# Token rows moved ahead in the level recursion, first pair of expert jobs ahead of the loop, roots on ScalarE from PSUM

**Profile.** One profiled execution on the slowest core, in us unless ns is written; L12 is line 12 of the kernel. 1 busy time (PEld: TensorE's weight loads), 2 busy tenths in 40 slices (PEclk: granted clock), 3 DMA queues, 4 the chain that ended last, 5 costly groups with the idle time before them and its releaser, 6 DMA issues.

```text
span 1907.6 us, 29358 instructions
## 1 busy us (share of the span) xinstructions
PE 1841.7 (97%) x11563; PEld 1519.1 (80%) x11563; DVE 1450.9 (76%) x1380; ACT 960.1 (50%) x845; POOL 102.8 (5%) x148
## 2 busy tenths in 40 slices
PE   7999999999999989997999999999999999999998
PEld 4878888788878678886888888888888888878886
DVE  5767667655545676455999999999999999989997
ACT  2131211444421312113777777777777777667775
POOL 0402211000011011000000000000000000000000
PEclk9999999999999999998999999999999999999999
DMA  9824467755264333233999998999989999889993
GB/s 379 276 96 160 159 217 241 261 191 177 87 234 142 111 123 134 91 132 123 336 372 369 368 369 305 365 365 373 368 304 355 375 369 373 306 324 367 369 370 142
DMA packets 220746, 504.59 MB, mean 265 GB/s; under 512 B 9904, under 2 KB 36784, under 8 KB 220544
## 3 DMA queue, kind: packets, MB, share of 16 engines
q1 hardware_dynamic: 208480, 460.65, 66.5%
q0 software_dynamic: 12192, 42.86, 6.6%
HBM read 502.43 MB, written 1.05 MB: 264 GB/s over the span
## 4 chain that ended last, share of the span: by engine, by line
PE 87%; DVE 8%; ACT 2%; issue 2%; DMA 1%; SPq 0%; DVEq 0%; ACTq 0%
PE ps L1707 26%; PE ps L2133 19%; PE ps L2135 19%; PE ps L2134 19%; DVE wide L1039 2%; DVE conv_y L1206 2%; PE ps L2339 1%; PE ps L2149 1%; DMA scr<-in_ada_w 1%; DVE w_lo L1421 1%; DVE scr L1017 1%; ACT w_hi L854 1%; DMA wide<-in_ada_w 0%; PE ps L2165 0%; PE ps L1987 0%
## 5 line engine op out<-in xcount | busy, mean ns | idle before, releaser
L1421 DVE TENSOR_TENSOR w_lo<-ring,w_hi 128x2048 fp32r<-128x2048 f32 x369 | 839.8, 2289 | 150.0 <-ACT w_hi L854 148.0
L854 ACT ACTIVATE w_hi<-ring 128x2048 fp32r<-128x2048 f32 x369 | 707.4, 1919 | 314.6 <-PE ps L2135 314.4
L2133 PE MATMUL ps<-w_hi,f_hi 128*128 128x512 f32 x1072 | 424.8, 396 | 13.7 <-issue 6.8
L2135 PE MATMUL ps<-w_hi,f_lo 128*128 128x512 f32 x1072 | 419.5, 391 | 0.0
L2134 PE MATMUL ps<-w_lo,f_hi 128*128 128x512 f32 x1072 | 419.0, 391 | 0.0
L1707 PE MATMUL ps<-h,ring 128*128 128x256 f32 x1392 | 324.4, 391 | 1.0 <-ACT h L708 0.7
L1707 PEld LDWEIGHTS ps<-h,ring 128*128 128x128 f32 x1392 | 268.0, 195 | 48.1 <-issue 8.2
L2133 PEld LDWEIGHTS ps<-w_hi,f_hi 128*128 128x128 f32 x1072 | 202.1, 188 | 58.3 <-issue 15.0
L2135 PEld LDWEIGHTS ps<-w_hi,f_lo 128*128 128x128 f32 x1072 | 202.0, 188 | 43.7
L2134 PEld LDWEIGHTS ps<-w_lo,f_hi 128*128 128x128 f32 x1072 | 202.5, 189 | 41.2
L2133 PE MATMUL ps<-w_hi,act_hi 128*128 128x512 f32 x536 | 216.0, 403 | 2.4 <-DVE w_lo L1421 1.5
(11 more groups left out here) (304 smaller groups left out, 1476.0 us busy)
## 6 DMA issues: line engine op xcount, KB each, us to landing
ring<-in_moe_w SPq DMA_DIRECT2D x336, 1024.0 KB, 7.1
ring<-in_w_in SPq DMA_DIRECT2D x20, 2048.0 KB, 9.7
wide<-in_ada_w POOLq DMA_DIRECT2D x80, 512.0 KB, 4.9
ring<-in_ffn_w SPq DMA_DIRECT2D x66, 512.0 KB, 4.5
ring<-in_w_o SPq DMA_DIRECT2D x4, 2048.0 KB, 11.2
scr<-in_ada_w SPq DMA_DIRECT2D x4, 1024.0 KB, 10.7
ring<-in_rwkv_proj SPq DMA_DIRECT2D x2, 2048.0 KB, 9.7
scr<-in_ada_w SPq DMA_DIRECT2D x4, 512.0 KB, 14.5
```

The costliest lines, as they stand in the source:

```text
L854: act.activation(w_hi[:, slot % N_SPLIT, :], pieces[:, slot, :], ACT.Identity).then_inc(hi_ready, 1)
L1421: dve.tensor_tensor(w_lo[:, slot % N_SPLIT, :], pieces[:, slot, :], w_hi[:, slot % N_SPLIT, :].bitcast(f32), ALU.subtract).then_inc(split_ ...
L2133: pe.matmul(dst, lh, rh, start=first, stop=False, skip_group_check=True)
L2135: return pe.matmul(dst, ll, rh, start=False, stop=last, skip_group_check=True)
```

**Starting point.**

| | before |
| --- | --- |
| time, median of 3 runs | 1913.88 us (1907.04 to 1914.73) |
| the profiled execution's own time | 1909.53 us |
| its span | 1907.6 us |
| TensorE matmul busy | 1841.7 us (97%) |
| VectorE busy | 1450.9 us (76%) |
| ScalarE busy | 960.1 us (50%) |
| mean granted TensorE clock | 0.983 of full |

**Task.**

```python
for l in range(DEPTH):
    h, gate = _ada(x, c, ada_w[l, 0], ada_b[l, 0], norm_g[l, 0])   # RMSNorm, modulated
    z = h @ w_cat
    y_pool = _pool_mixer(...)
    y_conv = _conv_module(...)
    y_rwkv, v_l = _rwkv7_branch(...)
    merged = g_p * y_pool + g_c * y_conv + g_r * y_rwkv
    x = x + gate * (merged @ w_o[l])
    h, gate = _ada(x, c, ada_w[l, 1], ada_b[l, 1], norm_g[l, 1])
    y = _swiglu(...) if l % 2 == 0 else _moe(...)
    x = x + gate * y
return _rms(x, final_norm_g)

# at the end of the RWKV branch, per head of 64 columns
o = ((o - mean) * lax.rsqrt(var + GN_EPS)).reshape(b_, s_, RWKV_W) * lnx_g + lnx_b
```

**Modification.** The transposes of `tok_a` and `tok_v` go directly behind the first run of levels 2 and 3, ahead of a gate block; the order of the banks follows. One convolution tap moves from level 1 to level 0, and in layer 1 one step on `ada_w` does too. The first pair of jobs is unrolled ahead of the loop on TensorE, VectorE and ScalarE, with the job count read behind it; the queue that loads weights issues the first pair's loads before it waits for the jobs. On VectorE the selection for the next pair moves from the pair's beginning into its opening pieces, and the low halves of the tokens come in between the arithmetic on jobs. The root of the second to fourth norm, and of the head norm, is computed by ScalarE from PSUM with scale and bias; reciprocal and product follow on VectorE, for the head norm in two halves. The root's table is loaded by an activation of its own at the beginning of those norms. The core of the diff (constants for the two biases and the semaphore `o_root` are added too):

```diff
-BACK_TAPS = (4, 8, 6, 0, 0, 0)
-BACK_ADA = ((3, 4, 4, 3, 3, 3), (2, 3, 3, 3, 3, 2))
+BACK_TAPS = (5, 7, 6, 0, 0, 0)
+BACK_ADA = ((3, 4, 4, 3, 3, 3), (3, 2, 3, 3, 3, 2))
...
-            order += run("gate_p", 0, 5) + run("tok_a", 0, 2)
-            order += run("gate_p", 5, 2) + run("tok_v", 0, 2)
-            order += run("gate_p", 7, 1) + run("akv", 0, 2) + run("mean_c", 0, 1)
+            order += run("gate_p", 0, 4) + run("tok_a", 0, 2)
+            order += run("gate_p", 4, 2) + run("tok_v", 0, 2)
+            order += run("gate_p", 6, 2) + run("akv", 0, 2) + run("mean_c", 0, 1)
...
+            moe_blocks(0, (0, 1), N_RAW_P)
             sp.wait_ge(jobs_ready, 1)
             n_pairs = sp.value_load(job_i[0:1, N_JOBS:N_JOBS + 1], min_val=NE // 2, max_val=N_JOBS // 2)
-            moe_blocks(0, (0, 1), N_RAW_P)
...
+            def norm_root(li):
+
+                act.wait_ge(ssum_ps, li + 1)
+                act.activation(rstd[:, :], bank(4, SEQ), ACT.Sqrt, bias=cc(C_EPS, 1)).then_inc(rstd_ready, 1)
+
+            def sqrt_table():
+
+                act.activation(c_sig[:, :], c_sig[:, :], ACT.Sqrt)
...
+                for i in range(2):
+                    act.wait_ge(zd_ready, ZD[l, "var"] + i + 1)
+                    act.activation(two(INV4, i), bank(2 + (ZD[l, "var"] + i) % 2, 512), ACT.Sqrt, scale=1.0 / 64,
+                                   bias=cc(C_EPS + 1, 1)).then_inc(o_root, 1)
                 gate(l, "gate_c", 5)
-                root(inv4_t)
...
                 level(l, 2)
+                tokens(l, "tok_a", kk_a)
                 gate(l, "gate_p", 4)
-                tokens(l, "tok_a", kk_a)
                 gate(l, "gate_p", 5)
                 level(l, 3)
+                tokens(l, "tok_v", vv)
                 gate(l, "gate_p", 6)
-                tokens(l, "tok_v", vv)
                 gate(l, "gate_p", 7)
...
+            pair_of_jobs(0, True)
+            act.wait_ge(jobs_ready, 1)
+            last_pair = act.value_load(job_i[0:1, N_JOBS + 3:N_JOBS + 4], min_val=NE // 2 - 1, max_val=N_JOBS // 2 - 1)
+            with act.Fori(1, last_pair) as pair:
                 pair_of_jobs(pair, True)
             pair_of_jobs(last_pair, False)
...
+                if li == 0:
+                    dve.wait_ge(ssum_ps, 1)
+                    inverse(rstd[:, :], dve.tensor_scalar(rstd[:, :], bank(4, SEQ), 1e-6, None, ALU.add))
+                    return
+                roots[0] += 1
+                dve.wait_ge(rstd_ready, roots[0])
+                link(dve.reciprocal(rstd[:, :], rstd[:, :]))
...
                 gated(l, "gate_c", 4)
                 for i in range(2):
-                    dve.tensor_scalar(two(INV4, i), take(512), 1.0 / 64, 64e-5, ALU.mult, ALU.add).then_inc(zd_free, 1)
-                dve.wait_ge(zd_free, zd[0])
-                inverse(inv4_t, None)
+                    dve.wait_ge(o_root, 2 * l + i + 1)
+                    take(512)
+                    dve.sem_inc(zd_free, 1)
+                    link(dve.reciprocal(two(INV4, i), two(INV4, i)))
+                    link(dve.tensor_tensor(two(O_ALL, i), two(O_ALL, i), two(INV4, i), ALU.mult))
                 gated(l, "gate_c", 5)
-                dve.wait_ge(rstd_ready, roots[0])
-                link(dve.tensor_tensor(o_all, o_all, inv4, ALU.mult))
...
                     lo(p0 + i, i % N_RAW_P)
+                    if more and i == 4:
+                        select_tokens(pair + 1)
+                    if more and i == 7:
+                        select_slots(pair + 1)
                     if i == 5:
...
             select_slots(0)
-            tokens_lo(0)
...
             link(dve.tensor_tensor(oh, oh, over[:, :].unsqueeze(1).broadcast_to([P, 3, NE]), ALU.mult))
+            tokens_lo(0)
...
-                if more:
-                    select_tokens(pair + 1)
                 dve.wait_ge(selt_ps, pair + 1)
                 by_slot = bank(3).rearrange("p (s n) -> p s n", s=2)
                 dve.tensor_reduce(slot_gate, by_slot, AX.X, ALU.add).then_inc(selt_ready, 1)
                 dve.tensor_scalar(sel_t[:, :, :], by_slot, 0.0, None, ALU.is_gt).then_inc(selt_ready, 1)
-                if more:
-                    select_slots(pair + 1)
-                moe_blocks(pair, N_SPLIT, None if more else fold_in)
+                moe_blocks(pair, N_SPLIT, more)
...
                 level(2)
+                token_rows("tok_a", at_)
                 gate(l, "gate_p", 4)
                 level_up(2)
-                token_rows("tok_a", at_)
                 gate(l, "gate_p", 5)
                 level(3)
+                token_rows("tok_v", vt_)
                 gate(l, "gate_p", 6)
                 level_up(3)
-                token_rows("tok_v", vt_)
                 gate(l, "gate_p", 7)
```

More of the change, by code:

```diff
@@ L64 @@
 C_ZERO = C_M256 + P
-C_END = C_ZERO + 256
+C_EPS = C_ZERO + 256
+C_END = C_EPS + 2
 PARAMS = [("norm_g", 16), ("ada_b", 48), ("pool_scale", 2), ("conv_w", 2 * CONV_K), ("conv_b", 2),
@@ L113, in shape_constants @@
     c[:, C_M256:C_M256 + P] = 1.0 / 256
+    c[:, C_EPS], c[:, C_EPS + 1] = 1e-6, 64e-5
     return c
@@ L351, in build_trunk @@
         s_ps, s_ready = sem("s_ps"), sem("s_ready")
-        o_tok, o_ps, o_ready, o_dev, o_sq, o_final, merged_ready = (
-            sem(n) for n in ("o_tok", "o_ps", "o_ready", "o_dev", "o_sq", "o_final", "merged_ready"))
+        o_tok, o_ps, o_ready, o_dev, o_sq, o_root, o_final, merged_ready = (
+            sem(n) for n in ("o_tok", "o_ps", "o_ready", "o_dev", "o_sq", "o_root", "o_final", "merged_ready"))
         piece_full = [sem(f"piece_full{i}") for i in range(N_RAW_P)]
@@ L689, in evac @@
                 act.activation(dst, bank(ZA[key] % 2, n)[rows, :], func, **kw).then_inc(za_done, 1)
-            roots = [0]
+            inverses = [0]
             def root(a):
-                roots[0] += 1
-                act.wait_ge(inv_in, roots[0])
+                inverses[0] += 1
+                act.wait_ge(inv_in, inverses[0])
                 act.activation(a, a, ACT.Sqrt).then_inc(rstd_ready, 1)
+            def norm_root(li):
[3 more added lines that the diff above has]
+                act.activation(c_sig[:, :], c_sig[:, :], ACT.Sqrt)
             def square_x(li, k):
@@ L723, in mixer @@
                         square_x(2, k)
-                    root(rstd[:, :])
+                    norm_root(2)
                     shifted(2, hT, h_ready)
@@ L918, in _ @@
             mixer(0)
+            sqrt_table()
             for k in range(KC):
@@ L922, in _ @@
                     hi((k - 2) // 2, (k - 2) // 2, 32)
-            root(rstd[:, :])
+            norm_root(1)
             shifted(1, f_hi, f_hi_ready)
@@ L940, in _ @@
                     hi_of(0, (k - 2) // 2)
-            root(rstd[:, :])
+            norm_root(3)
             shifted(3, hT, h_ready)
@@ L959, in _ @@
             tokens_hi(0)
-            act.wait_ge(jobs_ready, 1)
-            last_pair = act.value_load(job_i[0:1, N_JOBS + 3:N_JOBS + 4], min_val=NE // 2 - 1, max_val=N_JOBS // 2 - 1)
             def pair_of_jobs(pair, more):
@@ L976, in pair_of_jobs @@
                     tokens_hi(pair + 1)
-            with act.Fori(0, last_pair) as pair:
+            pair_of_jobs(0, True)
+            act.wait_ge(jobs_ready, 1)
+            last_pair = act.value_load(job_i[0:1, N_JOBS + 3:N_JOBS + 4], min_val=NE // 2 - 1, max_val=N_JOBS // 2 - 1)
+            with act.Fori(1, last_pair) as pair:
                 pair_of_jobs(pair, True)
@@ L1086, in norm_root @@
             def norm_root(li):
-                dve.wait_ge(ssum_ps, li + 1)
-                inverse(rstd[:, :], dve.tensor_scalar(rstd[:, :], bank(4, SEQ), 1e-6, None, ALU.add))
+                if li == 0:
[5 more added lines that the diff above has]
+                link(dve.reciprocal(rstd[:, :], rstd[:, :]))
             def token_lo(k):
@@ L1464, in ffn_block, with moe_blocks @@
                     lo(ffn_at(n) + 1 + i, slots[i])
-            def moe_blocks(pair, first, fold=None):
+            def moe_blocks(pair, first, more):
                 n, p0 = N_FFB + pair * N_EB, piece_at(pair)
@@ L1480, in moe_blocks @@
                         act_of(n, 1, EB)
-                if fold is not None:
-                    fold()
+                if not more:
+                    fold_in()
                 with dve.Fori(1, N_EB) as b:
@@ L1637, in _ @@
             dve.tensor_copy(job_i[0:1, :], job_f[0:1, :]).then_inc(jobs_ready, 1)
-            dve.wait_ge(jobs_ready, 1)
-            last_pair = dve.value_load(job_i[0:1, N_JOBS + 3:N_JOBS + 4], min_val=NE // 2 - 1, max_val=N_JOBS // 2 - 1)
             def add_in(k, src):
@@ L1683, in _ @@
             lo(piece_at(0) + 2, 2)
-            with dve.Fori(0, last_pair) as pair:
+            pair_of_jobs(0, True)
+            dve.wait_ge(jobs_ready, 1)
+            last_pair = dve.value_load(job_i[0:1, N_JOBS + 3:N_JOBS + 4], min_val=NE // 2 - 1, max_val=N_JOBS // 2 - 1)
```

(4 more changed lines are left out.)

**Estimate beforehand.** TensorE, busy for 97% of the span, was taken to bound the kernel, so only its standing or lower-clock time could be won. 12 + 6.5 - 1.5 + 2 = 19 us, from 1913.9 to 1895 us, range 1887 to 1905 us.

**After the run.** The kernel now needs 1.3% less time.

| | before | after |
| --- | --- | --- |
| time, median | 1912.12 us (4 runs, 1907.04 to 1914.73) | 1885.94 us (4 runs, 1883.98 to 1887.9) |
| ratio of after to before | | 0.9866, 95% interval 0.9845 to 0.9886 |
| span of the profiled execution | 1907.6 us | 1886.0 us |
| TensorE matmul busy in the span | 1841.7 us | 1835.5 us |

The kernel became faster by 25.6 us by the ratio (0.0134 x 1912.12 us), 21.8 to 29.6 us by its interval. That lies outside the predicted range of 1887 to 1905 us, on the fast side.

A forecast was written before the change was run, and what follows sets the result against it.

The forecast's parts named there:

- The levels: Level recursion of both mixers: transposes of token rows find their PSUM banks free; 5 us in layer 0, 7 us in layer 1.
- The entry to the experts: Experts' start: unrolled, TensorE begins about 6 us earlier, not reading the job count first; about 6.5 us won.
- The cost of entering the loop late: Experts' loop: the job-count read moves behind the first pair and may cost 1.5 us there.
- The roots: Head norms and three other norms: 0.6 us per layer and 0.3 us per norm, 2 us in all.
- The rival: Experts' loop: third code copy and late loop entry stop all engines some 7 us at two borders; 1924 us; slower 0.03.

**Why the prediction was too cautious.**

The forecast was 1895 us, 19 us less, from three places; the kernel took 1885.94 us, 25.6 us less by the ratio. The main cause of the faster kernel is the order of the transposes of token rows: with nothing else changed it took 1899.95 us against 1910.17 us, 11.3 us less by the ratio (7.6 to 14.9). In what follows, "the levels" are the stretch from VectorE's first to its last product with a block of the gate `gate_p` in each mixer, in which TensorE computes these blocks and the triangular levels in turn, and "the entry" is the stretch from the scaling of the norm ahead of the experts to the experts' first SiLU product. Lengths of stretches are those of one profiled execution of each kernel.

**The levels, forecast 12 us: the right mechanism, sized too small.** The forecast said that TensorE's transposes of token rows wait for PSUM banks that VectorE frees only after its background work, 13.0 us in four waits, and that 5 us in layer 0 and 7 us in layer 1 would be won. Layer 0 went from 58.41 to 52.88 us, 5.5 us, and layer 1 from 64.14 to 52.98 us, 11.2 us: 16.7 us. The step that failed is the size of this term. The forecast took the 13.0 us of waits, held some of them back because the wait "does not vanish", and gave the matmuls at the lower clock no term, though it had read 4.78 us where 3.72 us is the time at full clock. The runs showed 1.2 us of TensorE's standing time left in the levels, so 11.8 us of waits were won, and 4.9 us more came from the same matmuls at full clock: TensorE's busy time fell from 53.80 to 52.29 us in layer 0 and from 55.77 to 52.39 us in layer 1. The miss is in layer 1, whose two waits of 5.4 and 3.0 us alone are more than the 7 us forecast for it.

The gain can be counted on VectorE too. It stood up to 5.03 us ahead of a gated product, waiting for the gate that TensorE had begun late. With the order of the token rows alone these waits fell from 27.0 to 11.9 us, by the 15.1 us by which the levels became shorter. But 11.9 us of them stayed, so VectorE's idle time does not say what can be won: after the change TensorE is busy for 52.3 of the 52.9 us of each layer, and its own work is the limit there.

**The moved tap and step had no term.** In layer 1 a convolution tap and a step of 1.28 us on `ada_w` went to the level in which VectorE has idle time. On top of the new order this made the levels 1.6 us shorter (34.22 to 32.59 us from the fourth to the last of the products with the gate). In layer 0, with a tap moved and no step, it added nothing. Alone, the two constants were worth 4.0 us (2.3 to 5.9).

**The clock, without a term in the levels, is three tenths of their gain.** Behind three of the four waits the granted clock was low: 0.67 in the stretch of the gate after the longest one, between the two levels of 1.2 and 2.4 GHz, and 16 matmuls took 5.07 us instead of 3.72 us. With products of zeros in these waits and the order as before, the same gate took 3.62 us, the levels 5.1 us less and the entry 2.0 us less, and the kernel 6.7 us less (4.4 to 8.8). The page "TensorE: Matmul & The Clock Gate" of the Trainium skill, section "What's actually happening", says that the clock has two states that depend on how busy the array was; the rows agree, with 0.50 granted at the entry before and 1.00 with the idle time filled.

**The entry to the experts, forecast 6.5 us: right in kind, measured 8.3 us.** The forecast took the 6.77 us in which TensorE waited for the job count, and let VectorE's arithmetic and third weight piece take some of it back. The entry went from 42.02 to 33.71 us. The matmuls began 6.4 us earlier, where about 6 us were forecast (25.87 to 19.49 us after the scaling of the norm). The other 1.9 us are the start at full clock, which the forecast had taken up, but together with a loss on VectorE's side, 0.5 us net: before, the ten matmuls from 900.8 to 905.2 us had a granted clock of 0.50.

**The cost of entering the loop late, forecast 1.5 us: not there.** With only the first pair of jobs moved ahead of the loop, and VectorE's work around it, the kernel took 1902.52 us against 1910.17 us, 8.8 us less by the ratio (5.3 to 12.2). The part behind the first SiLU product was 989.20 us against 990.59 us before, shorter by 1.4 us, and TensorE shows 0.2 us of "issue" (waiting for nothing that the profile shows) in the whole span after the full change.

**The roots, forecast to bring 2 us: they cost.** With only the roots changed the kernel took 1912.79 us, 2.7 us more (1.0 to 4.6). The forecast listed the right pieces for the head norm (the affine step saved, the reciprocal kept, a gated product put ahead) but summed them without the table load and the roots that now precede the reciprocal: the head norm took 15.6 us in place of 15.4 us. It also left out that the later gated product holds up the last gate and with it the load of `w_o`, on which TensorE waited 2.7 us in place of 1.5 us; the 48 matmuls behind this wait took 12.29 us in place of 10.60 us, at a granted clock of 0.86. In the full change they took 10.60 us, so the cost of 2.7 us is not fully explained. The norms ahead of the dense part and of the experts did gain some 0.5 us each.

**The rival** was 1924 us, with 7 us lost at each border of a copy of the pair's code. TensorE's list of waits has no such row.

In sum: the levels 16.7 us where 12 were forecast, the entry and the experts 9.4 us where 5 were, and in the full change nothing to be seen from the roots where 2 were. That is 26 us. It leaves out stretches in which both kernels do the same work and which were 4.7 us longer in the profiled execution after the change. The four parts run alone (the order, the moved tap and step, the first pair ahead of the loop, the roots) multiply to 0.9888 (0.9941 x 0.9979 x 0.9954 x 1.0014), the full change measured 0.9866 (0.9845 to 0.9886). The product counts the overlap of order and taps twice and still is the smaller gain. This difference, 4 us, is within the intervals of the parts, and its cause stays open.

**What to carry to other kernels.**

Where two engines hand buffers back and forth, a wait of the one has its answer in a wait of the other, and a new order can shorten both. Take the busier of the two and add up its own waits and what its instructions lose at the lower clock: here TensorE's 13.0 us and 4.9 us, of which 16.7 us were won. VectorE's waits ahead of its products, 27.0 us, were no measure of it. And ask for each wait that is shortened what else was timed by it: a later release of one bank moved a 4 MB load here, and TensorE waited 1.2 us longer for it.

**What the runs showed of the hardware.**

TensorE's waits in layer 1 (5.4 and 3.0 us) were longer than those in layer 0 (3.1 and 1.5 us). One likely reason is in both kernels. A convolution tap on VectorE takes 0.50 us; in each of two levels of layer 1 one took 3.2 us. The chain of waits of the kernel before, in order of time (start us, us, what), at the first of the two places:

```profile
695.84 3.22 DVE conv_y L1206
...
699.08 0.50 DVE conv_y L1206
```

GpSimd worked meanwhile (timeline of the same kernel):

```profile
696.25 2.50 POOL L635 TENSOR_TENSOR scr<-scr,cst 128x512 f32<-128x512 f32 x2
```

The long tap ends at 699.06 us, when GpSimd's two masks, until 698.75 us, are done. In layer 0 the same masks fell at 182.25 us upon VectorE's additions, which have one operand in PSUM, and these took 0.68 us as elsewhere. The Trainium skill, in the page "GPSIMD Engine Reference", section "1. Specifications", says that GpSimd shares its SBUF interfaces with VectorE and is in contention with VectorE instructions that have two SBUF inputs; the tap has two, and the trace agrees with 3.22 against 0.50 us. No run here moved the masks, so this cause is argued from the overlap and not shown by an experiment.
